# Long convolution of a hybrid block: GpSimd folds and gates in chunks during attention, and one product per tap tile gives sums and differences

## The chip, the cores and the metric

The kernel runs on one core of a Trainium2 chip, in float32 with weights and activations split in a high and a low part (three products per matrix product). The metric is the device time of one execution in microseconds. Engines: PE is TensorE, DVE VectorE, ACT ScalarE, POOL GpSimd, SP SyncE.

## The reference, cut to what matters

Two blocks of two layers each run on 256 tokens of width 1024. The change is in the second block's layer 0, which mixes global attention (256 tokens with 256 context rows) and a long convolution ("hyena") of 512 channels in two orders. Both sequences (tokens and context) pass through the convolution.

```python
def hyena_filters(n, w1, b1, w2, b2, freq, w3):
    z = hyena_positional_features(n)
    hdn = jnp.sin(fr * (z @ w1 + b1)); hdn = jnp.sin(fr * (hdn @ w2 + b2))
    filt = hdn @ w3                                   # two orders, forward and backward
    return filt.reshape(n, HYENA_ORDER, 2, HYENA_WIDTH) * decay[:, None, None, :]

def bidir_long_conv(z, h_fwd, h_bwd, d_skip):
    taps = concatenate([h_fwd, zeros_like(h_fwd[:1]), h_bwd[:0:-1]], axis=0)
    taps = taps * lax.rsqrt(jnp.sum(taps * taps, axis=0, keepdims=True) + EPS)
    y = irfft(rfft(z, n=2 * n) * rfft(taps, n=2 * n), n=2 * n)[:, :n]
    return y + z * d_skip

def hyena_branch(u, ...):
    uc = centred_depthwise_conv(u, conv_w, conv_b)
    parts = jnp.split(uc, HYENA_ORDER + 1, axis=-1); z = parts[0]
    for o in range(HYENA_ORDER):
        z = parts[o + 1] * bidir_long_conv(z, filt[:, o, 0], filt[:, o, 1], d_skip[o])
    return z

y = concatenate([y_a * silu(ag), y_b * silu(hg)], axis=-1)     # the two gates
```

## The kernel before, in words

Each engine has its own instruction list, written out by hand in program order; semaphores connect them (`filled` and `emptied` for the eight PSUM banks, named signals for the rest). An engine waits in order: whatever stands behind a waiting instruction waits too. A bank is chosen when a product is recorded: the one opened longest ago.

The attention of the layer runs in 16 pairs of units. Between two pairs TensorE projects one group of 128 features of the two sequences (`("in2f", 0, c)`, 24 products each). Groups 0 to 11 are the inputs of the convolution, c = 0 to 3 for z, 4 to 7 for the first gate, 8 to 11 for the last gate, all kept in `uc`; groups 12 to 15 are the attention gate `ag`, 16 to 19 the convolution's gate `hg`. VectorE empties a group last. It also makes the low parts of the weights (`w_low`, L1902), for which four buffers exist.

The convolution uses the symmetry of the transform: rows n and 255 - n are folded to a sum and a difference, each transformed with a half-size table (two tiles of 128, cosine and sine), and the taps likewise as forward plus backward and forward minus backward.

- GpSimd, during the attention, folds the four z groups in place with three operations each (L2733, L2735, L2737), issues the loads of the decay and of `w3` (L2740, L2742), waits for all 16 pairs and issues the Fourier tables (L2745, L2746). It then waits for all 20 groups, folds the four gate groups (L2752, L2753), multiplies the last gate with `hg` in one operation of 2048 columns (L2754), adds the squares of the second order (L2756, L2758), and makes sum and difference of its taps. Later it does the cross terms of each spectrum (L2767, L2768) and, after the first transform back, rebuilds Z for the second order (L2771, L2772).
- TensorE (the calls after `turn_z()`): transposes of z, eight products of taps (L1230, hidden layer of 64 rows by `w3`), the energy (L1238, a column sum of squares by `ones`), spectra of the filters (L1257), the skip term as one row (L1246), transforms of each sequence (`transform`, L1289), transposes of the gate (L1278), transforms back (L1297), gate rows (L1033), and then the output projection.
- VectorE first gates the attention output (L2596, 2048 columns), takes the tap products times decay (L2524), clears the first backward tap (L2527), forms the sum (L2600), adds squares (L2534, L2536), forms the difference (L2603), refines the scale (`scale_delta`, L2544), and multiplies spectra (L2585) and folded rows (L2593).
- ScalarE squares taps (L1772), takes logarithm and exponent for the first guess of the scale (L1780, L1782), copies banks (L1437) and scales the folded gate (L1805) and the last gate (L1812).

Of the kernel before, what the change touches and what calls it, by code (L numbers as in the profile page):

```python
# [30 lines left out]
P = 128  # L31
# [47 lines left out]
LATE = 2 + 5 + 1 + 2 + 6 + 4 + 3 + 2  # L79
# [5 lines left out]
def constants():  # L85
# [45 lines left out]
    parts += [np.cos(turns_fwd)[::-1], np.cos(turns_fwd), np.sin(turns_fwd)]  # L131
# [86 lines left out]
def two_blocks(nc, A, C, out):  # L218
    ctx = ExitStack()
    with ctx:  # L220
# [31 lines left out]
        hid = sb("hid", [HID, 8])  # L252
        hidden_out = sb("hidden_out", [HID, SEQ])
        hy_cols = sb("hy_cols", [P, 7, 4])
# [92 lines left out]
        gate_sides = carve(at, 4, 2, 2, P)  # L347
        all_taps = [carve([base + 4096 + 2048 * od], 2, 2, HY) for od in range(2)]
        taps_sums = [carve([28 * D], 2, HY), carve([2048], 2, HY)]
# [4 lines left out]
        hy_v, hy_t, hy_delta = (hy_cols[:, n, :] for n in range(4, 7))  # L354
# [4 lines left out]
        hyena_w2 = carve(at, HID)[0:HID, :]  # L359
        turns_of = carve(at, SEQ)[0:HID, :]  # L360
        hidden = (carve(at, SEQ)[0:HID, :], hidden_out[:, :])
        decay = carve([14336], 2, HY)
        w3 = [carve([n], HY)[0:HID, :] for n in (16384, 16384 + HY, 17408, 15360)]
# [3 lines left out]
        turns_ahead = carve([29 * D], 3, 2, P)  # L367
        y_tmp = carve([2048], 2, N4)
        y_odd = carve([q_at + 2 * D], 2, 2, P)
        Y = [carve([0], 4, HY), carve([ag_at + 2048], 4, HY)]  # L370
        G1 = carve([uc_at + 4 * N4], 2, 2, HY)
        crossed = carve([16384], 2, 2, HY)
# [98 lines left out]
        first_tap_cleared = Signal(sem("first_tap_cleared"), [(0,), (1,)])  # L471
        taps_summed = Signal(sem("taps_summed"), [(0,), (1,)])
        taps_mixed_1 = sem("taps_mixed_1")
        squares_summed_1 = sem("squares_summed_1")
        delta_scaled = Signal(sem("delta_scaled"), [(0,), (1,)])
        z_folded = sem("z_folded")
        gate_folded = sem("gate_folded")
# [5 lines left out]
        taps_mixed = sem("taps_mixed")  # L483
# [25 lines left out]
        out_gated = Signal(sem("out_gated"), [("o2",), ("y", 0, 0), ("y", 0, 1), ("y", 1, 0), ("y", 1, 1), ("y3",)])  # L509
# [83 lines left out]
        def _(pe):  # L593
# [141 lines left out]
            def hidden_product(n):  # L735

                if n == 0:
                    pe.wait_ge(hidden_loaded, 3 * 16)
# [5 lines left out]
                close_bank(mm(o[0:HID, 0:SEQ], w, x, start=True, stop=True), "f", n)  # L744
# [480 lines left out]
            def taps_products(od):  # L1225

                for d in range(2):
                    for t in range(TILES):
                        o = open_bank("tap", od, d, t)
                        ins = mm(o[:, :], hidden[1][:, t * P:(t + 1) * P], w3[2 * od + d], start=True, stop=True)  # L1230
                        close_bank(ins, "tap", od, d, t)

            def energy_product(od):
# [3 lines left out]
                for c in range(4):  # L1237
                    ins = mm(o[:, c:c + 1], work[:, c * P:(c + 1) * P], ones[:, 0:1], start=True, stop=True)  # L1238
                close_bank(ins, "energy", od)

            def delta_rows(od):

                pe.wait_ge(*delta_scaled.at(od))
# [5 lines left out]
            def filter_spectra(od, which, t):  # L1249

                if which:
                    pe.wait_ge(*(taps_mixed_1, 2) if od else (taps_mixed, 1))
                elif t == 0:
                    pe.wait_ge(*emptied("delta", od))
                o = open_bank("spec", od, which, t)
                taps = all_taps[od][:, 1, t, :] if which else taps_sums[od][:, t, :]
                close_bank(mm(o[:, :], turns_filter[:, which, t, :], taps, start=True, stop=True), "spec", od, which, t)  # L1257

            def turn_z():

                for c in range(4):
                    pe.wait_ge(z_folded, c + 1)
                    o = open_bank("zg", c)
                    for s in range(2):
                        for odd in range(2):
                            n, at = (2 * s + odd) * P, s * SEQ + (1 - odd) * P
                            ins = tr(o[:, n:n + P], uc[:, c, at:at + P], ident[:, :])
                    close_bank(ins, "zg", c)

            def turn_gate():  # L1270

                for c in range(4):
                    pe.wait_ge(gate_scaled, c + 1)
                    o = open_bank("zg", 4 + c)
                    for s in range(2):
                        for odd in range(2):
                            n = (2 * s + odd) * P
                            ins = tr(o[:, n:n + P], gate_sides[:, c, odd, s, :], ident[:, :])  # L1278
# [1608 lines left out]
```

## Time and profile before

| | us |
|---|---|
| median of 3 runs | 1485.29 (1481.9 to 1487.43) |
| profiled execution, its own time | 1483.27 |
| its span | 1481.5 |
| TensorE busy in the span | 1419.3 (96%) |
| VectorE, ScalarE, GpSimd busy | 917.6, 773.5, 152.7 |
| 1154.3 to 1218.8 us: TensorE, VectorE, GpSimd busy | 49.25, 50.69, 42.50 of 64.5 |

The span is the time on the core from the first to the last instruction; the run's own time holds 1.8 us more. A matmul of 512 float32 columns leaves two records. In a timeline, rows of one kind are merged ("x8"); the bracket at the end is the idle time of the engine before them and what ended it. [...]

### The profile page before, as it was taken

The numbers are of one execution on the slowest core, as the hardware profiler recorded it, in microseconds if no ns is written. First come the engines' busy times: TensorE is split into PE (matmuls) and PEld (weight loads), VectorE is DVE, ScalarE is ACT, GpSimd is POOL, SyncE is SP. The second block draws the span as 40 slices with busy tenths as digits, with TensorE's granted clock in tenths as the row PEclk, the third lists the DMA queues.
The fourth block names the chain that finished last, engine by engine and source line by source line (L and its number), as shares of the span: only waits on it lengthen the run. The fifth ranks groups of instructions, "written<-read, shape, count | busy, mean of one in ns | idle before, by whom it ended". The sixth has DMA issues, their size and how long they took to land.

```text
span 1481.5 us, 21298 instructions
## 1 busy us (share of the span) xinstructions
PE 1419.3 (96%) x8232; PEld 1150.1 (78%) x8232; DVE 917.6 (62%) x1618; ACT 773.5 (52%) x1281; POOL 152.7 (10%) x188
## 2 busy tenths in 40 slices
PE   7999989999999999998999999999999789999998
PEld 6887767799887787776789978787777348777776
DVE  4555668666544554566856666577553775669665
ACT  5445776455444444687445545334456322544873
POOL 6040000000000000000000000002000660132220
PEclk9999999999999999999999999999999899999999
DMA  9784326697555755332689654463223001255100
GB/s 280 253 189 121 121 90 246 180 272 212 185 185 171 281 174 169 96 130 89 238 243 250 194 181 164 167 170 86 58 80 92 25 1 57 73 164 142 58 30 29
DMA packets 183555, 220.29 MB, mean 149 GB/s; under 512 B 6667, under 2 KB 103477, under 8 KB 183456
## 3 DMA queue, kind: packets, MB, share of 16 engines
q1 hardware_dynamic: 179376, 211.65, 45.4%
q0 software_dynamic: 3040, 7.28, 2.6%
q8 instruction: 66, 1.08, 0.3%
q14 instruction: 33, 0.27, 0.1%
q10 hardware_dynamic: 1040, 0.00, 0.0%
HBM read 215.90 MB, written 3.01 MB: 148 GB/s over the span
## 4 chain that ended last, share of the span: by engine, by line
PE 41%; DVE 8%; ACT 3%; issue 2%; POOL 1%; DVEq 0%; ACTq 0%
PE bank L634 10%; PE bank L636 10%; PE bank L635 10%; PE bank L1150 2%; PE bank L1113 1%; DVE w_low L1902 1%; PE bank L1126 1%; PE bank L651 1%; DVE arena L2322 1%; PE bank L1289 1%; ACT w_high L1430 1%; PE bank L721 1%; DVE arena L2419 1%; PE bank L1309 0%; PE bank L1297 0%
## 5 line engine op out<-in xcount | busy, mean ns | idle before, releaser
L1902 DVE TENSOR_TENSOR w_low<-raw,w_high 128x1024 fp32r<-128x1024 f32 x344 | 413.4, 1213 | 296.1 <-ACT w_high L1430 292.0
L1430 ACT ACTIVATE w_high<-raw 128x1024 fp32r<-128x1024 f32 x352 | 364.8, 1046 | 327.2 <-PE bank L636 257.9
L634 PE MATMUL bank<-w_high,acts_r 128*128 128x512 f32 (+1 forms) x848 | 342.5, 404 | 19.3 <-DVE arena L2153 10.7
L636 PE MATMUL bank<-w_high,acts_r 128*128 128x512 f32 (+1 forms) x848 | 332.7, 392 | 0.0
L635 PE MATMUL bank<-w_low,acts_r 128*128 128x512 f32 (+1 forms) x848 | 332.5, 392 | 0.0
L634 PE MATMUL bank<-acts_r,w_high 128*128 128x256 f32 (+1 forms) x736 | 229.8, 312 | 1.3 <-DVE arena L2381 1.3
L636 PE MATMUL bank<-acts_r,w_low 128*128 128x256 f32 (+1 forms) x736 | 226.5, 308 | 0.0
L635 PE MATMUL bank<-acts_r,w_high 128*128 128x256 f32 (+1 forms) x736 | 225.4, 306 | 0.0
L634 PEld LDWEIGHTS bank<-w_high,acts_r 128*128 128x128 f32 x848 | 161.0, 190 | 67.1 <-DVE arena L2153 13.3
L636 PEld LDWEIGHTS bank<-w_high,acts_r 128*128 128x128 f32 x848 | 161.3, 190 | 37.2
L635 PEld LDWEIGHTS bank<-w_low,acts_r 128*128 128x128 f32 x848 | 161.6, 191 | 32.9 <-issue 0.2
L634 PEld LDWEIGHTS bank<-acts_r,w_high 128*128 128x128 f32 x736 | 139.0, 189 | 9.8 <-DVE arena L2381 1.7
L635 PEld LDWEIGHTS bank<-acts_r,w_high 128*128 128x128 f32 x736 | 139.6, 190 | 6.6
L636 PEld LDWEIGHTS bank<-acts_r,w_low 128*128 128x128 f32 x736 | 138.2, 188 | 7.6
L634 PE MATMUL bank<-w_high,hidden_r 128*128 128x512 f32 (+1 forms) x304 | 119.1, 392 | 0.0
L636 PE MATMUL bank<-w_high,hidden_r 128*128 128x512 f32 (+1 forms) x304 | 118.6, 390 | 0.0
L635 PE MATMUL bank<-w_low,hidden_r 128*128 128x512 f32 (+1 forms) x304 | 118.6, 390 | 0.0
L634 PEld LDWEIGHTS bank<-w_high,hidden_r 128*128 128x128 f32 x304 | 57.3, 188 | 13.7 <-issue 0.8
L636 PEld LDWEIGHTS bank<-w_high,hidden_r 128*128 128x128 f32 x304 | 57.2, 188 | 13.2
L635 PEld LDWEIGHTS bank<-w_low,hidden_r 128*128 128x128 f32 x304 | 57.3, 188 | 12.9
L2726 POOL DMA_DIRECT2D arena<-in_norm_final x1 | 0.6, 554 | 620.3 <-DVE arena L2215 620.3
L2257 DVE TENSOR_TENSOR arena<-arena 128x512 f32<-128x512 f32 x32 | 22.1, 692 | 39.0 <-ACT hidden_r L1624 39.0
(331 smaller groups left out, 1713.1 us busy)
## 6 DMA issues: line engine op xcount, KB each, us to landing
raw<-in_w_in SPq DMA_DIRECT2D x69, 1024.0 KB, 5.1
raw<-in_w_up SPq DMA_DIRECT2D x64, 512.0 KB, 6.9
raw<-in_w_down SPq DMA_DIRECT2D x32, 1024.0 KB, 4.9
raw<-in_w_ada SPq DMA_DIRECT2D x24, 1024.0 KB, 7.7
raw<-in_w_in SPq DMA_DIRECT2D x34, 512.0 KB, 5.1
raw<-in_w_o SPq DMA_DIRECT2D x8, 1024.0 KB, 8.0
raw<-in_w_out SPq DMA_DIRECT2D x8, 1024.0 KB, 5.0
raw<-in_w_out_c SPq DMA_DIRECT2D x4, 768.0 KB, 4.9
```

Of the source, the lines that this page charges most:

```text
L634: mm(o, lh, rh, start=start, stop=False)
L635: mm(o, lh, rl, start=False, stop=False)
L636: return mm(o, ll, rh, start=False, stop=stop)
L651: ins = mm(o[:, c:c + P], X[:, x0 + t, k * P:(k + 1) * P], scales[:, t, 0:P], start=True, stop=True)
L721: ins = mm(o[32 * j:32 * (j + 1), :], cond[:, 4 * h + j, :], w[:, j, :], start=h == 0, stop=h == 1)
L1113: ins = mm(o[side][:, 0:N4 - first], q[rows, h // 2, t * P:(t + 1) * P], k[rows, first:N4], start=n == 0, stop=n == 2)
L1126: ins = tr(o[:, n * P:(n + 1) * P], S4[:, u % 4, n * P:(n + 1) * P], ident[:, :])
L1150: mm(o[side * DH:(side + 1) * DH, 0:P], v, PT2[:, side, n * P:(n + 1) * P], start=n == 0, stop=n == len(blocks) - 1)
L1289: close_bank(mm(o[:, :], turn, Z[:, s, odd, :], start=True, stop=True), "zf", od, s, m, odd)
L1430: run(A_(high, src, ACT.Copy), (high_ready, n + 1))
L1902: run(V.tensor_tensor(low, src, high.bitcast(F32), ALU.subtract), split_done(n))
L2257: run(V.tensor_tensor(v, t, t, ALU.mult))
```

## The change

1. GpSimd folds all eight groups (z and first gate) during the attention, as sum and difference into `folded`, two operations each; chunk 0 goes to a lent place and is copied at the end. It starts when the last late head product is filled. VectorE waits for the folds once, ahead of pair 14.
2. The gating of the attention output (`gate_attention`) and of the last gate (`gate_last`) are four operations each of 512 columns on GpSimd, six of the eight ahead of the last score. VectorE's L2596 and GpSimd's L2754 are gone.
3. The hidden layer is made twice, on 128 partitions. `w3` has forward columns on the upper 64 rows and backward ones on the lower 64, negated by GpSimd for the difference. So one product gives the sum or the difference of the taps, and L2527, L2600, L2603 and GpSimd's pair for the second order are gone. The energy is half the sum of their squares.
4. The small operands of the scale stand in the energy's PSUM bank. The order changes on TensorE (second energy behind the gate's transposes, first transform back and the last filter product ahead of the gate rows), on ScalarE (spectra and gate scaling ahead of the second squares), and on VectorE (`gate_folded_rows(0)` ahead of `finish_spectra(1)`).

VectorE, where the convolution begins. Before (the second row has the taps from PSUM):

```order
L2596 TENSOR_TENSOR arena<-arena 128x2048
L2524 TENSOR_TENSOR arena<-bank,arena 128x512 x3
L2527 MEMSET arena 1x512
L2524 TENSOR_TENSOR arena<-bank,arena 128x512
L2600 TENSOR_TENSOR arena<-arena 128x1024
L2534 TENSOR_TENSOR arena<-arena 128x1024
L2536 TENSOR_TENSOR arena<-arena 128x512
L2603 TENSOR_TENSOR arena<-arena 128x1024
L2524 TENSOR_TENSOR arena<-bank,arena 128x512 x2
L2544 TENSOR_SCALAR hy_cols<-bank 128x4
```

And now:

```order
L2526 TENSOR_TENSOR arena<-bank,arena 128x512 x4
L2533 TENSOR_TENSOR arena<-arena 128x1024
L2535 TENSOR_TENSOR arena<-arena 128x512
L2526 TENSOR_TENSOR arena<-bank,arena 128x512 x2
L2544 TENSOR_SCALAR bank<-bank 128x4
```

Four taps and the two adds of squares are left ahead of the first energy.

GpSimd from the Fourier loads to the second order's squares. Before:

```order
L2745 DMA arena<-const_fourier 128x1024
L2746 DMA arena<-const_fourier 128x768
L2752 TENSOR_TENSOR arena<-arena 128x256
L2753 TENSOR_TENSOR arena<-arena 128x256
...
L2754 TENSOR_TENSOR arena<-arena 128x2048
L2756 TENSOR_TENSOR arena<-arena 128x1024
L2758 TENSOR_TENSOR arena<-arena 128x512
L2759 TENSOR_TENSOR arena<-arena 128x1024
L2761 TENSOR_TENSOR arena<-arena 128x1024
L2767 TENSOR_TENSOR arena<-arena 128x512
```

Now, from the loads of `w3`:

```order
L2747 DMA arena<-in_hy_w_2 64x512 x8
L2754 TENSOR_TENSOR arena<-arena 128x512 x2
L2768 TENSOR_SCALAR arena<-arena 64x512 x2
L2754 TENSOR_TENSOR arena<-arena 128x512
L2760 TENSOR_TENSOR arena<-arena 128x512 x3
L2775 DMA arena<-const_fourier 128x1024
L2776 DMA arena<-const_fourier 128x512
L2760 TENSOR_TENSOR arena<-arena 128x512
L2754 TENSOR_TENSOR arena<-arena 128x512
L2781 TENSOR_TENSOR arena<-arena 128x1024
L2783 TENSOR_TENSOR arena<-arena 128x512
L2789 TENSOR_TENSOR arena<-arena 128x512
```

Two operations of 512 columns are left between the Fourier loads and the squares (L2781, L2783).

TensorE around the transform of sequence 1 and the gate rows. Before:

```order
L1289 MATMUL bank5<-arena 128x512
L1278 MATMUL bank4<-ident,arena 128x128 x4
L1278 MATMUL bank6<-ident,arena 128x128 x4
L1278 MATMUL bank0<-ident,arena 128x128 x4
L1278 MATMUL bank7<-ident,arena 128x128 x4
L1289 MATMUL bank1<-arena 128x512
...
L1257 MATMUL bank1<-arena 128x512
L1033 MATMUL bank2<-ident,ada_t 128x128 x4
...
L1297 MATMUL bank6<-arena 128x512 x2
```

Now (L1237 is the energy of the second order, L1292 a transform back, L1252 a filter product, L1032 gate rows):

```order
L1284 MATMUL bank3<-arena 128x512
L1273 MATMUL bank5<-ident,arena 128x128 x4
L1273 MATMUL bank4<-ident,arena 128x128 x4
L1273 MATMUL bank6<-ident,arena 128x128 x4
L1273 MATMUL bank0<-ident,arena 128x128 x4
L1237 MATMUL bank7<-ones,arena 128x1 x4
L1284 MATMUL bank1<-arena 128x512
...
L1292 MATMUL bank1<-arena 128x512 x2
L1292 MATMUL bank2<-arena 128x512 x2
L1252 MATMUL bank3<-arena 128x512
L1032 MATMUL bank5<-ident,ada_t 128x128 x4
```

The second energy product has moved from inside the first filter products to behind the gate's transposes.

The core of the diff:

```diff
 def taps_products(od):
-    for d in range(2):
-        for t in range(TILES):
+    for odd in (1, 0):
+        for t in (0, 1):
...
-            ins = mm(o[:, :], hidden[1][:, t * P:(t + 1) * P], w3[2 * od + d], start=True, stop=True)
+            ins = mm(o[:, :], hidden[1][:, t * P:(t + 1) * P], w3[2 * od + odd], start=True, stop=True)
...
+            pe.wait_ge(rows_folded, 8)
             turn_z()
             pe.wait_ge(*sin_ready.at(1))
-            pe.wait_ge(w3_loaded, 4 * 16)
+            pe.wait_ge(w3_loaded, 8 * 16)
+            pe.wait_ge(w3_negated, 2)
...
             filter_spectra(0, 0, 1)
-            energy_product(1)
             filter_spectra(0, 0, 0)
             transform(0, 0)
             turn_gate()
+            energy_product(1)
             transform(0, 1)
             delta_rows(1)
             filter_spectra(1, 1, 0)
             filter_spectra(1, 1, 1)
             filter_spectra(1, 0, 1)
+            transform_back(0)
             filter_spectra(1, 0, 0)
             gate_rows(0, 2)
-            transform_back(0)
             transform_back(1)
```

```diff
# ScalarE
             square_taps(0)
             guess_energy(0)
+            act.wait_ge(*emptied("tap", 1, 0, 1))
+            take_spectra(0)
+            act.wait_ge(*emptied("energy", 0))
+            act.wait_ge(rows_folded, 8)
+            for c in range(4):
+                g = folded[4 + c]
+                A_(g, g, ACT.Copy, scale=hy_rn[:, 0, c:c + 1]).then_inc(gate_scaled, 1)
             square_taps(1)
-            act.wait_ge(*emptied("tap", 1, 1, 1))
-            take_spectra(0)
...
+            take_turned(G1, 4)
             guess_energy(1)
-            take_turned(G1, 4)
```

```diff
# VectorE
-            run(V.tensor_tensor(oT2, o2T, ag, ALU.mult), out_gated.by("o2"))
             dve.wait_ge(decay_loaded, 16)
+            scale_taps(0, 1)
             scale_taps(0, 0)
-            scale_taps(0, 1)
-            run(V.tensor_tensor(taps_sums[0], all_taps[0][:, 0], all_taps[0][:, 1], ALU.add))
             sum_squares()
-            run.settle()
-            run(V.tensor_tensor(all_taps[0][:, 1], all_taps[0][:, 0], all_taps[0][:, 1], ALU.subtract), (taps_mixed, 1))
-            scale_taps(1, 0)
+            scale_taps(1, 1)
             scale_delta(0)
-            scale_taps(1, 1)
+            scale_taps(1, 0)
...
             add_delta(1)
-            finish_spectra(1)
             for c in range(4):
                 dve.wait_ge(*emptied("zg", 4 + c))
             gate_folded_rows(0)
+            finish_spectra(1)
             gate_folded_rows(1)
```

```diff
# GpSimd
+            pool.wait_ge(*filled("heads", 0, 0, 3))
+            for c in range(8):
                 pool.wait_ge(*emptied("in2f", 0, c))
...
+                x, dst = uc[:, c, :].rearrange("p (s n) -> p s n", s=2), folded[c] if c else lent
+                left, right = x[:, :, 0:P], x[:, :, SEQ - 1:P - 1:-1]
+                run(G.tensor_tensor(dst[:, 0], left, right, ALU.add))
+                run(G.tensor_tensor(dst[:, 1], left, right, ALU.subtract), (rows_folded, c) if c else None)
+                run.settle()
+            run(G.tensor_copy(folded[0], lent), (rows_folded, 8))
...
+            def gate_attention(c):
+                pool.wait_ge(*emptied("in2f", 0, 12 + c))
+                pool.wait_ge(*emptied("o", 2, 4 * c + 3))
+                G.tensor_tensor(oT2[:, c, :], o2T[:, c, :], ag[:, c, :], ALU.mult).then_inc(o2_gated, 1)
+
+            def gate_last(c):
+                pool.wait_ge(*emptied("in2f", 0, 16 + c))
+                g = uc[:, 8 + c, :]
+                run(G.tensor_tensor(g, g, hg[:, c, :], ALU.mult), silu_used.by(0) if c == 3 else None)
+
+            gate_attention(0)
+            gate_attention(1)
+            pool.wait_ge(w3_loaded, 8 * 16)
+            pool.wait_ge(o2_gated, 2)
+            for od in range(2):
+                w = w3[2 * od + 1][HID:P, :]
+                G.tensor_scalar(w, w, -1.0, None, ALU.mult).then_inc(w3_negated, 1)
+            pool.wait_ge(w3_negated, 2)
+            gate_attention(2)
+            for c in range(3):
+                gate_last(c)
             for i in range(PAIRS):
                 pool.wait_ge(*filled("o", 2, i))
...
+            gate_last(3)
+            gate_attention(3)
```

## Rows read from the trace of the kernel before

**Rows 1.** The page, its first line.
```profile
span 1481.5 us, 21298 instructions
```

**Rows 2.** Waits of TensorE, 1150 to 1235 us: us in total, times, longest.
```profile
PE bank L1238 <- DVE arena L2536: 7.8, 1, 7.8
PE bank L1289 <- POOL arena L2772: 3.6, 2, 1.9
PE bank L1238 <- POOL arena L2758: 2.7, 1, 2.7
```

**Rows 3.** Timeline of TensorE: start us, us, line, operation, count, [idle before].
```profile
1154.34 7.13 PE L1230 MATMUL bank<-arena,hidden_out 64*128 64x512 f32 x16
1188.60 1.06 PE L1278 MATMUL bank<-ident,arena 128*128 128x128 f32 x8 [1.14 <-DVE hy_cols L2544]
1189.50 3.60 PE L1289 MATMUL bank<-arena 128*128 128x512 f32 x8
1197.81 3.73 PE L1033 MATMUL bank<-ident,ada_t 128*128 128x128 f32 x32
1201.38 7.03 PE L1297 MATMUL bank<-arena 128*128 128x512 f32 x16
1215.68 3.67 PE L1289 MATMUL bank<-arena 128*128 128x512 f32 x8 [1.71 <-POOL arena L2772]
```

**Rows 4.** Timeline of VectorE.
```profile
1154.71 2.81 DVE L2596 TENSOR_TENSOR arena<-arena 128x2048 f32<-128x2048 f32 x1
1157.45 2.00 DVE L2524 TENSOR_TENSOR arena<-bank,arena 128x512 f32<-128x512 f32 x3
1164.32 4.87 DVE L2536 TENSOR_TENSOR arena<-arena 128x512 f32<-128x512 f32 x1
1169.22 1.23 DVE L2603 TENSOR_TENSOR arena<-arena 128x1024 f32<-128x1024 f32 x1
1171.75 0.16 DVE L2544 TENSOR_SCALAR hy_cols<-bank 128x4 f32<-128x4 f32 x1
1208.52 2.35 DVE L2593 TENSOR_TENSOR arena<-bank,arena 128x1024 f32<-128x1024 f32 x2 [1.05 <-PE bank L1297]
```

**Rows 5.** Timeline of ScalarE.
```profile
1171.15 0.26 ACT L1780 ACTIVATE hy_cols<-bank,eps_col 128x4 f32<-128x4 f32 x1 [9.66 <-PE bank L1238]
1171.55 1.13 ACT L1772 ACTIVATE arena<-arena 128x512 f32<-128x512 f32 x2
1177.24 2.54 ACT L1805 ACTIVATE arena<-arena,hy_cols 128x512 f32<-128x512 f32 x4
```

**Rows 6.** Timeline of GpSimd.
```profile
1163.17 5.47 POOL L2754 TENSOR_TENSOR arena<-arena 128x2048 f32<-128x2048 f32 x1
1175.69 2.35 POOL L2756 TENSOR_TENSOR arena<-arena 128x1024 f32<-128x1024 f32 x1 [7.05 <-ACT arena L1772]
1178.12 1.26 POOL L2758 TENSOR_TENSOR arena<-arena 128x512 f32<-128x512 f32 x1
1210.96 3.25 POOL L2771 TENSOR_TENSOR arena<-arena 128x512 f32<-128x512 f32 x1 [0.92 <-DVE arena L2593]
```

**Rows 7.** Windows: PE, PEld, DVE, ACT, POOL busy, PEclk, DMA; and a stall.
```profile
1181.25:1184.75 3.50, 3.50 (x6) 1.38 (x5) 2.51 (x3) 0.00 (x0) 2.79 (x2) 0.51 0.01 2
1210.00:1220.00 10.00, 7.99 (x20) 3.74 (x21) 9.65 (x8) 0.00 (x0) 9.09 (x7) 1.00 0.01 2
...
216.57 0.80 PE L634 MATMUL bank<-w_high,acts_r 128*128 128x512 f32 x1 [3.91 <-DVE arena L2153]
216.57:222.25 5.68, 5.68 (x17) 4.74 (x18) 2.09 (x4) 0.69 (x2) 0.00 (x0) 0.51 0.01 3
```

**Rows 8.** The weights' splits, 1040 to 1150 us, and a window of it.
```profile
L1902 DVE TENSOR_TENSOR w_low<-raw,w_high x14: 1224/1224/1226, 1043.1 to 1148.4; 128x1024 fp32r<-128x1024 f32 x14
1100.00:1150.00 50.00, 50.00 (x314) 39.06 (x313) 21.12 (x46) 29.45 (x64) 2.64 (x5) 1.00 0.29 85
```

**Rows 9.** DMA issues, 1150 to 1170 us: size, us to landing.
```profile
arena<-const_fourier POOLq DMA_DIRECT2D x1, 384.0 KB, 4.2
```

More of the change, by code:

```diff
@@ L1237, in energy_product @@
                 for c in range(4):
-                    ins = mm(o[:, c:c + 1], work[:, c * P:(c + 1) * P], ones[:, 0:1], start=True, stop=True)
+                    ins = mm(o[:, c:c + 1], squares[od][:, 0, c * P:(c + 1) * P], ones[:, 0:1], start=True, stop=True)
                 close_bank(ins, "energy", od)
             def delta_rows(od):
-                pe.wait_ge(*delta_scaled.at(od))
+                pe.wait_ge(*emptied("energy", od))
                 o = open_bank("delta", od)
@@ L1969, in hidden_layer @@
             def hidden_layer(n):
-                a, k = hidden[n], turns_of
+                a = hidden[n]
                 dve.wait_ge(*filled("f", n))
-                run(V.tensor_scalar(a, bank("f", n)[0:HID, 0:SEQ], hid[:, n:n + 1], hid[:, 2:3], ALU.add, ALU.mult), emptied("f", n))
+                m = (HID, P)[n]
+                k = turns_of[0:m, :]
+                run(V.tensor_scalar(a, bank("f", n)[0:m, 0:SEQ], hid[0:m, n:n + 1], hid[0:m, 2:3], ALU.add, ALU.mult), emptied("f", n))
                 run.settle()
@@ L2517, in _, with scale_taps, sum_squares @@
             attention2(0)
-            def scale_taps(od, d):
-                taps = all_taps[od]
+            def scale_taps(od, odd):
                 for t in range(TILES):
-                    dve.wait_ge(*filled("tap", od, d, t))
-                    run(V.tensor_tensor(taps[:, d, t, :], bank("tap", od, d, t)[:, :], decay[:, t, :], ALU.mult), emptied("tap", od, d, t))
-                    if d and t == 0:
-                        run.settle()
-                        run(V.memset(taps[0:1, 1, 0, :], 0.0), first_tap_cleared.by(od))
-                        run.settle()
-                run.settle()
-            def sum_squares():
-                dve.wait_ge(*taps_squared.at(0))
-                run(V.tensor_tensor(work[:, 0:1024], work[:, 0:1024], work[:, 1024:2048], ALU.add))
-                run.settle()
-                run(V.tensor_tensor(work[:, 0:512], work[:, 0:512], work[:, 512:1024], ALU.add), taps_summed.by(0))
+                    dve.wait_ge(*filled("tap", od, odd, t))
+                    run(V.tensor_tensor(all_taps[od][:, odd, t, :], bank("tap", od, odd, t)[:, :], decay[:, t, :], ALU.mult),
+                        emptied("tap", od, odd, t))
+            def sum_squares():
+                q = squares[0]
+                dve.wait_ge(*taps_squared.at(0))
+                run(V.tensor_tensor(q[:, 0:2], q[:, 0:2], q[:, 2:4], ALU.add))
+                run.settle()
+                run(V.tensor_tensor(q[:, 0], q[:, 0], q[:, 1], ALU.add), taps_summed.by(0))
             def scale_delta(od):
-                y = hy_rn[:, od, :]
+                e, y = bank("energy", od), hy_rn[:, od, :]
+                v, t, delta = e[:, 0:4], e[:, 4:8], e[:, 8:12]
                 dve.wait_ge(*taps_guess.at(od))
```

172 lines of the change are left out of this document (79 added, 93 removed).

## The prediction

> **What bounds the kernel now.** I read the page first, then the list of waits on TensorE, then the timelines of the four engines between 1150 and 1240 us, where the long convolution of the second block's first layer runs. The span is 1481.5 us [rows 1], and in most of its slices TensorE is busy without a gap, so only a stage where it stands still, or runs at half clock, can give much. In the convolution it stands for 7.8 us until VectorE's second add of squares (L2536) ends, 3.6 us in two pieces until GpSimd's L2772 ends, and 2.7 us until GpSimd's L2758 [rows 2]. [...]
>
> Why L2536 is late is on VectorE's own timeline: a gating of 2048 columns (2.81 us), four products taken from PSUM, a sum of taps, the first add of squares, and then 4.87 us for an add of 512 columns [rows 4]. That add lies inside GpSimd's L2754 (1163.17 to 1168.64) [rows 6], and ends 0.55 us after it. VectorE operations that read a bank and one tile beside GpSimd are not slowed: three of L2524 take 2.00 us while GpSimd folds [rows 4]. [...]
>
> **The change, step by step.** All times are on the old trace's axis and at full clock; the clock is charged at the end. I follow TensorE from the first product of taps at 1154.34 [rows 3] to the start of the last forward transform, 1215.68 before [rows 3], since from there on nothing is altered in the order of any engine.
>
> 1. Taps to energy. The gating, the memset, the sum and L2754 are gone from here; GpSimd does the gating in four chunks, of which only the fourth and one chunk of the last gate fall behind 1154.5. Both end near 1157.2 (two of 1.26, as L2758 [rows 6]). Eight products still take 7.13 us [rows 3], so the fourth is filled at 1154.34 + 3.6 = 1157.9. VectorE takes it in 0.67 (2.00 / 3), ScalarE squares it in 0.6 (1.13 / 2) [rows 4, 5], and the two adds then have no GpSimd beside them: 1.23 as the free 1024 column L2603 [rows 4], and 0.67 as half of it with its fixed part. That is 1161.2, while TensorE is itself busy with taps to 1161.47. So the energy product starts at about 1161.5 instead of 1169.24: 7.7 us, the largest term. TensorE becomes the bound of this piece.
>
> 2. Energy to the last filter product. Energy 1.06, as eight small records take at full clock [rows 3]; ScalarE's guess 0.5 (two steps of L1780's size, 0.26 [rows 5]); VectorE's refinement 1.25 (seven operations in both versions, six deep, 0.16 each as L2544 [rows 4], with 0.05 between), now on PSUM. I price the PSUM operands at nothing, since L2544 reads PSUM already; the other bound is +1.0, six steps of twice that. The delta row may go at 1164.45 and takes as much as the energy, 1.06. Two filter products fill that wait. VectorE then takes two taps (1.3) and adds the row (0.67), so the last filter product runs from 1166.45 to 1167.35.
>
> 3. Transform of sequence 0, 3.60 [rows 3], and the gate's transposes, two times 1.06: 1173.05. In the new order the second energy product stands here.
>
> 4. Its supply is the next wait. ScalarE is free for it after the taps of bank 1 at 1165.75: two spectra copies 1.3, four scalings 2.54 [rows 5], and only then the second squares, 2 x 1.13 = 2.25 [rows 5]: 1171.9. GpSimd's adds are 2.35 and 1.26 [rows 6], and nothing of VectorE's with two SBUF inputs stands beside them: 1175.7. TensorE waits 2.7 us, the same length as before. GpSimd's own sum and difference of taps behind them (2.35 each by their columns) are gone, but the first spectra of GpSimd now queue behind this reduction: ready at 1178.4 and 1180.9, in time for the products they release.
>
> 5. TensorE alone then carries the chain: energy 1.05, transform 3.60, delta 1.05, three filter products 2.7 (0.9 each, 3.60 / 4), first transform back 3.5 (half of 7.03, [rows 3]), filter 0.9, gate rows 3.73 [rows 3], second transform back 3.5. That is 20.0, to 1195.7. VectorE's first gating of the folded rows (2.35) and two finishing pairs end at 1192.6, beside it. The first half of Z is ready then, so the first of the two old waits for L2772 (3.6 us together, [rows 2]; the second is 1.71, [rows 3]) goes.
>
> 6. The last wait stays: VectorE 2.35 [rows 4], then GpSimd 3.25 and, for the second, 1.26 [rows 6], where 3.25 holds a wait for VectorE's 2048 column split. Before, the way from the end of the last transform back (1201.38 + 7.03 = 1208.41) to 1215.68 was 7.27 [rows 3]; so 1195.7 + 7.27 = 1202.95. TensorE has a transform of 3.6 us to put there and stands for about 3.6 us.
>
> Sum at full clock: 1215.68 - 1202.95 = 12.7 us.
>
> 7. Clock. The stall of 2.7 us [rows 2] was followed by 3.5 us at half clock, one of 3.91 us elsewhere by 5.68 us, and the two of under 2 us around 1210 to 1216 by none (1.00) [rows 7]. So I charge the wait of step 4 with 3.5 / 2 = 1.7 us, which moves all of step 5. For the 3.6 us of step 6 I take 2.2, between 1.7 and 5.68 / 2 = 2.8, the middle since it lies between the two stalls. Net: 12.7 - 3.9 = 8.8 us.
>
> 8. The attention before it. GpSimd now does 16 folds, a copy, three gatings, three last gates and two negations (some 20 us in all, by 1.26 for 512 columns [rows 6]) beside 14 splits of weights, which read two SBUF tiles and take 1.22 us each [rows 8]. A split may be held by one GpSimd operation, up to 1.3 us. I take nothing: splits run in four buffers, a quarter feeds TensorE for 24 products, and TensorE is busy for 50.00 of 50 us from 1100 to 1150 [rows 8]. Bounds: 0 and 14 x 1.3 = 18 us if nothing hid it. [...]
>
> 9. Loads and waits. w3 becomes eight issues in place of four, released by the scores of pair 11, four pairs before TensorE wants the negated rows at 1154.3; with a landing of some 5 us the negations are long done. The Fourier tables are issued behind three chunks of the last gate whose inputs are ready a pair earlier, and are released by the last attention product, before 1154.3, as now; they land 4.2 us later [rows 9], by 1158.5, and are wanted at 1162.6. So nothing; if that cover of 4 us went, each us late would be a us of TensorE. The hidden layer has twice the partitions in the same columns, with two small loads and one 64x1 operation more, hundreds of us earlier: nothing.
>
> **The time.** Profiled run 1483.27 us for the span of 1481.5, and 2.0 under the median 1485.29. I move the median: 1485.29 - 8.8 = 1476.5 us.
>
> **The rivals.** (a) The clock stays high at both waits: 12.7 us, 1472.6. For: a TensorE that is busy to the edge of a short stall; against: the 2.7 us stall sufficed [rows 7]. (b) Both waits cost 5.7 us of half clock as after 3.91 us, 2.85 each: 12.7 - 5.7 = 7.0, 1478.3, within 0.5%. (c) Small waits on PSUM operands and semaphores that I priced at nothing, or step 4 longer: the second squares stand behind six ScalarE operations, so each delay there reaches TensorE whole; 3 us give 1479.5. (d) Slower: GpSimd in the attention. If VectorE's split is held at each of 14 quarters by a full 1.3 us and this reaches TensorE, 18.2 us are lost against 8.8 won: 1494.7. It decides when more than 0.63 us per split (8.8 / 14) gets through. Against it: TensorE is busy without a gap there [rows 8], and a late split has to outlast the buffered quarters. (e) The change does not do what it says, GpSimd still meeting VectorE's adds: L2536 keeps its 4.87 us, the first term is 4.2 us shorter, 1480.7.
>
> **Chances.** Forecast 0.50; (a) 0.16; (b) 0.12; (c) 0.12; (d) 0.05; (e) 0.05. A measurement of this kernel can tell about 0.5%, 7.4 us (three runs spread over 5.5). The forecast's own spread of 2 us puts a little of it within that: faster 0.64, same 0.31, slower 0.05. Range 1470 to 1483.5: it takes in (a), (b), (c) and (e), and leaves (d) out.
>
> **What would show it.** Right: energy starts within 0.3 us of the last tap product; L2535 takes near 0.7 us; two TensorE waits over 2 us are left, on the second energy product and on the last transform, each followed by a clock of 0.5; the last transform starts about 50 us after the first tap product instead of 61.3; no wait for splits in the attention. Wrong: a wait on a w_low split or on w3 before the taps, a second energy product more than 4 us late, or a stretch from the first tap product of over 54 us.

## The result, and the profile after

The kernel after took 1465.93 us (median of four runs, 1464.02 to 1468.37) against 1483.60 of before in the same session (1481.84 to 1487.43). The ratio is 0.9874 with a 95% interval of 0.9855 to 0.9892: 17.7 us faster, where the prediction had 8.8 and a range that ended at 1470.

```profile
span 1462.2 us, 21305 instructions
```

The span answers to [rows 1]; it is 1.8 us under that execution's own time, 1464.02. TensorE's timeline in the convolution answers to [rows 3]; columns are start, busy time, engine, line, operation, tiles, shape and count, with the idle time before it and what ended it in brackets. The eight tap products are the 16 records of its first row.

```profile
1145.74 7.03 PE L1229 MATMUL bank<-arena,hidden_out 128*128 128x512 f32 x16
1152.77 1.05 PE L1237 MATMUL bank<-ones,arena 128*128 128x1 f32 x8
...
1158.42 3.60 PE L1284 MATMUL bank<-arena 128*128 128x512 f32 x8
...
1166.71 1.05 PE L1237 MATMUL bank<-ones,arena 128*128 128x1 f32 x8 [2.95 <-POOL arena L2783]
1167.63 5.38 PE L1284 MATMUL bank<-arena 128*128 128x512 f32 x8
...
1188.35 3.60 PE L1284 MATMUL bank<-arena 128*128 128x512 f32 x8
1195.83 5.37 PE L1284 MATMUL bank<-arena 128*128 128x512 f32 x8 [3.88 <-POOL arena L2794]
```

The energy product (L1237) starts the moment the tap products (L1229) end: the 7.8 us of [rows 2] are gone. Two waits of over 2 us are left, on the second energy product and on the last transform (L1284), and each is followed by a transform of 5.4 us in place of 3.60. The granted clock in these places answers to [rows 7] (columns: stretch, its length, busy time and count of TensorE, of its weight loads, VectorE, ScalarE and GpSimd, then the granted clock of TensorE as a share of full speed, the DMA share and GB/s):

```profile
1168.76:1172.18 3.42, 3.42 (x5) 1.34 (x5) 3.02 (x7) 0.00 (x0) 2.79 (x3) 0.53 0.01 2
1172.20:1190.00 17.80, 17.59 (x70) 9.66 (x69) 8.93 (x11) 7.82 (x11) 7.45 (x6) 0.99 0.00 0
...
1196.50:1200.00 3.50, 3.50 (x6) 1.40 (x5) 3.16 (x4) 0.00 (x0) 3.50 (x4) 0.54 0.02 5
```

VectorE and GpSimd, answering to [rows 4] and [rows 6]:

```profile
1150.77 1.23 DVE L2533 TENSOR_TENSOR arena<-arena 128x1024 f32<-128x1024 f32 x1 [0.70 <-ACT arena L1772]
1152.03 0.69 DVE L2535 TENSOR_TENSOR arena<-arena 128x512 f32<-128x512 f32 x1
...
1190.92 2.28 DVE L1908 TENSOR_TENSOR acts_r<-arena,acts_r 128x2048 fp32r<-128x2048 f32 x1
```

```profile
1146.06 1.27 POOL L2760 TENSOR_TENSOR arena<-arena 128x512 f32<-128x512 f32 x1 [0.30 <-DVE arena L2366]
1147.30 1.27 POOL L2754 TENSOR_TENSOR arena<-arena 128x512 f32<-128x512 f32 x1
1162.96 2.36 POOL L2781 TENSOR_TENSOR arena<-arena 128x1024 f32<-128x1024 f32 x1 [14.40 <-ACT arena L1772]
...
1191.09 3.24 POOL L2793 TENSOR_TENSOR arena<-arena 128x512 f32<-128x512 f32 x1 [5.83 <-DVE arena L2597]
```

GpSimd is idle from 1148.6 to 1163.0, so the add of squares that took 4.87 us takes 0.69 (L2535). From the first tap product to the last transform it is 1195.83 - 1145.74 = 50.09 us; before it was 61.34. The prediction had 48.6, with 1.7 of clock 50.3. So this piece gives 11.25 us, as forecast; of them 1.7 are lost again in the last transform itself (5.37 us where it took 3.67), which leaves about 9.5.

The rest stands ahead of the convolution: the first tap product starts at 1145.74 instead of 1154.34 [rows 3], 8.6 us earlier, after work that the change does not edit. Both traces have 8232 records of TensorE's products; the 6480 ahead of the first tap product are the same in kind and order. Laid side by side, the one after gains a little in nearly every long row of products. In such a row, 240 products of 512 columns without a gap, the starts of the first and of the operation behind the last are 56.23 us apart before and 56.00 after. In the up projection of the second block, 600 records that are mostly products of 256 columns, they are 72.06 and 69.00 us apart.

### The profile page after: what moved, and what is told of

The parts are those of the page before. It is cut to its first block, busy times and chain, and to the rows that moved or that the text cites. A ratio compares the mean times of both kernels' runs of the same rounds, so it can differ in the third digit from the quotient of the medians.

```text
span 1462.2 us, 21305 instructions
## 1 busy us (share of the span) xinstructions
PE 1406.9 (96%) x8232; PEld 1140.0 (78%) x8232; DVE 903.5 (62%) x1613; ACT 773.1 (53%) x1282; POOL 153.1 (10%) x199
## 3 DMA queue, kind: packets, MB, share of 16 engines
q10 hardware_dynamic: 1040, 0.00, 0.0%
## 4 chain that ended last, share of the span: by engine, by line
PE 36%; DVE 10%; ACT 3%; issue 2%; DMA 1%; POOL 1%; SPq 0%; DVEq 0%; ACTq 0%
PE bank L633 9%; PE bank L635 9%; PE bank L634 9%; DVE w_low L1901 2%; PE bank L1149 2%; PE bank L1112 1%; PE bank L1125 1%; ACT w_high L1427 1%; DVE arena L2323 1%; DMA raw<-in_w_up 1%; PE bank L650 1%; PE bank L1284 1%; DMA raw<-in_w_ada 1%; DVE arena L2329 1%; DVE arena L2420 1%
```

## The experiments

Two theories were left for these 8.6 us. Theory L: the diff makes the tile `hy_cols` two columns of four smaller, since the scale's operands moved to PSUM. So the arena, the one large tile that lies behind it in SBUF and holds nearly all working tiles, moves 32 bytes down in every partition, from byte 106464 to 106432; its place sets how fast products follow each other. Theory E: an accident of one execution.

**The two kernels again.** No edit.

> The kernel before, unaltered, for a second profiled execution. Theory L (the place of the working tiles in SBUF, which the change moved 32 bytes down, sets the pace of back-to-back products): products of 256 columns again follow each other every 120.0 ns on average and those of 512 columns every 234.3 ns, as in the first profile; the first product of taps starts at 1154 us within 1.5. Theory E (the pace is an accident of one execution, and so is the time won ahead of the convolution): the pace differs from 120.0 in some stages, by 2 ns or more, and the first product of taps lies several us from 1154. Time 1483 to 1487 by both.

> The kernel after, unaltered, for a second profiled execution. Theory L: 256 column products every 117.8 ns, dropping to 113.3 in the up projection of the second block, 229.3 ns for 512 columns in the attention, and the first product of taps near 1145.7. Theory E: another pace, and the first product of taps between 1148 and 1154. By both the piece from the first product of taps to the last forward transform takes 50 us within 1.7, since half a clock stretch more or less is 1.7. Time 1464 to 1468.

Measured: 1482.97 us (ratio to before 0.9994, 0.9981 to 1.0007) and 1466.91 (0.9879, 0.9860 to 0.9898). The 240 products take 56.23 and 56.00 us again, the piece from taps to last transform 63.02 and 50.06. The first tap product is at 1156.80 and 1146.31. For the kernel before this is 2.5 us from the first profile, more than the 1.5 expected, and 1.7 of it is half clock: 23.9 us at the lower clock ahead of it in place of 20.5, and a stretch at half clock costs half its length (after's transform at 1167.63 took 1.78 us longer than 3.60 with 3.42 us at a granted 0.53). One thing did not repeat: the 600 records took 72.08 and 71.27 us, so the 69.00 of the first profile, where the interval fell to 113.3 ns part of the way through and then stayed there, belongs to that execution; in this one it was 117.8. That part of theory L's expectation was missed. The rest repeated: theory E falls.

**The change with the arena where it was.**

```diff
-        hy_cols = sb("hy_cols", [P, 5, 4])
+        hy_cols = sb("hy_cols", [P, 7, 4])
```

> The kernel after with the small tile of columns kept at its old size, so that every working tile lies 32 bytes higher, where it lay before. Theory L: the unforecast part goes away: pace back to 120.0 and 234.3 ns, first product of taps near 1153, time 1472 to 1474. Theory E: nothing that the address does, 1464 to 1468. Theory O (something else of the changed program, such as the smaller table of constants or the order of loads): 1464 to 1468 with the first product of taps near 1146.

Measured: 1475.57 us (1475.09 to 1477.98), ratio 0.9944 (0.9928 to 0.9959); first tap product at 1155.29, 240 products in 56.23 us, 600 records in 72.08. The paces ahead of the convolution are those of before, and what is left of the gain, 8.2 us, is near the 8.8 of the prediction. In this profile the piece to the last transform is 51.24 us and not 50.1, with 7.3 us of half clock in it in place of 3.4. The other 9.1 us (1475.57 less the 1465.9 and 1466.9 of after, whose mean is 1466.4) went away with 32 bytes of address. The expected first tap product (1153) was two us off, the time of 1472 to 1474 a little low. Theory O, something else of the changed program, falls for the kernel after.

**The kernel before, arena lower.** A first attempt made `hid` 16 bytes smaller. The sizes of the tiles in these kernels add up to the distances given below only with every tile at a multiple of 32 bytes; by that sum it moved nothing:

```diff
-        hid = sb("hid", [HID, 8])
+        hid = sb("hid", [HID, 4])
```

> The kernel before with one small tile 16 bytes a partition smaller, so that every working tile lies 32 bytes lower, where it lies after the change. Theory L: 256 column products every 117.8 or 113.3 ns, first product of taps near 1147, time 1476 to 1478. Theories E and O: 1482 to 1487, first product of taps near 1154.

Measured: 1484.83 us (ratio 1.0004, 0.9995 to 1.0013), 56.23 and 72.08 us: a third profile of the kernel before, and no evidence on the theories, since the words "lies 32 bytes lower" were wrong. The second attempt moved it:

```diff
-        hid = sb("hid", [HID, 8])
+        hid = sb("hid", [P, 8])
...
-        hy_cols = sb("hy_cols", [P, 7, 4])
+        hy_cols = sb("hy_cols", [P, 6, 4])
...
-        hy_v, hy_t, hy_delta = (hy_cols[:, n, :] for n in range(4, 7))
+        hy_t, hy_v, hy_delta = hid[:, 4:8], hy_cols[:, 4, :], hy_cols[:, 5, :]
```

> The kernel before with the one change of address that the change makes by the way: one of its seven small columns moves into a free part of another small tile, so that the arena with all working tiles starts at byte 106432 of a partition (a multiple of 64) in place of 106464 (32 over one). Theory A (a start at a multiple of 64 bytes lets products of TensorE follow each other faster): 256 column products every 118 ns or less, first product of taps near 1146, time 1473 to 1477 (the 1483.8 of before less the 8.7 to 9.2 us that the same 32 bytes are worth in the kernel after). Theory O (something else of the changed program is needed as well): 1482 to 1487, 120.0 ns.

Measured: 1477.28 us (1474.44 to 1478.05), ratio 0.9958 (0.9943 to 0.9973), first tap product at 1146.92, the 240 products in 56.00 us and the 600 in 71.09. That is just above the 1473 to 1477 expected, and below theory O's range. The place makes the kernel before faster too; whether the multiple of 64 is the reason was still open.

**Other places.** In both, an unused tile is cut down and stands right ahead of the arena.

```diff
-        small = sb("small", [P, 64])
...
+        small = sb("small", [P, 56])
         arena_cols = 30720
```

> The kernel after with an unused tile cut down and put right ahead of the arena, which then starts at byte 106400, again 32 over a multiple of 64. Theory A: 1474 to 1478, 256 column products every 120.0 ns. Theory B (the lower the arena lies, the faster, or only its old place is bad): 1464 to 1468.

The same with 48 in place of 56:

> As the last, with the arena at byte 106368, a multiple of 64 and of 128. Theory A: 1464 to 1468. Should 128 bytes count as well, less, with 256 column products below 117.8 ns in all stages. Theory B: 1464 or less. An effect of just the one place 106432: 1474 to 1478.

Measured: 1467.16 us (ratio 0.9896, 0.9882 to 0.9911) at byte 106400, and 1456.88 (0.9821, 0.9806 to 0.9835) at 106368. Theory A falls (106400 is no multiple of 64, and is as fast as 106432), and so does the one lucky place; 1456.88 is faster than every expectation but theory B's "1464 or less".

**The weights moved too.** Two unused tiles of 32 bytes stand ahead of the split weights and behind them, and `small` with 48 columns ahead of the arena keeps that at 106432.

```diff
+        ahead = sb("ahead", [P, 8])
         w_high = ctx.enter_context(nc.sbuf_tensor("w_high", [P, SPLITS, QUARTER], F32R))
         w_low = ctx.enter_context(nc.sbuf_tensor("w_low", [P, SPLITS, QUARTER], F32R))
+        behind = sb("behind", [P, 8])
```

> The kernel after with the arena at byte 106432 as it is, but the two tiles of split weights 32 bytes higher, at 32 over a multiple of 64. If what counts is that every tile TensorE reads starts at a multiple of 64: slower than 1466 by 5 us or more. If only the arena counts: 1464 to 1468.

Measured: 1469.05 us (0.9907, 0.9891 to 0.9924), by neither expectation. Its 600 records take 70.45 us, near the 70.72 of the arena at 106400 and not the 71.27 of the place it kept; its products of 512 columns in the attention follow each other every 233.1 ns, as at 106400 (233.2) and not as in after (229.3). In both the distance from `w_high` to the arena is 57120 bytes. That gave theory D, the distance between the two tiles that a product reads. The next kernel has the same two unused tiles, and `small` with 40 columns.

> The kernel after with the arena at byte 106400 and the tiles of split weights at 49312 and 65696, all of them 32 over a multiple of 64, so that the distance from weights to arena is a multiple of 128 again, as in the run with the arena at 106368. Theory D (the distance between the two tiles that a product reads, counted modulo 128, sets the pace): 512 column products of the attention and the up projection of 256 columns go as in that run, first product of taps near 1137, time 1454 to 1459. Theory A2 (each tile for itself should start at a multiple of 64): 1467 or more.

Measured: 1456.40 us (0.9811, 0.9792 to 0.9831), first tap product at 1137.06, 240 products in 54.43 us: the figures of 106368, at addresses that are all 32 over a multiple of 64. A2 falls. Here are the first and last product of the 240 and what stands behind them, first from the kernel after with the arena at its old place (distance 57184), then with it at 106368 (57088):

```profile
385.73 0.40 PE L633 MATMUL bank<-w_high,hidden_r 128*128 128x512 f32 x1
...
441.73 0.40 PE L635 MATMUL bank<-w_high,hidden_r 128*128 128x512 f32 x1
441.96 0.49 PE L663 MATMUL bank<-ident,X 128*128 128x128 f32 x3
```

```profile
383.06 0.40 PE L633 MATMUL bank<-w_high,hidden_r 128*128 128x512 f32 x1
...
437.26 0.39 PE L635 MATMUL bank<-w_high,hidden_r 128*128 128x512 f32 x1
437.49 0.38 PE L663 MATMUL bank<-ident,X 128*128 128x128 f32 x2
```

The record of each product takes the same 0.39 or 0.40 us in both, longer than the 0.23 us to the start of the next, so the records overlap. The pace is only in the starts: 441.96 - 385.73 = 56.23 us and 437.49 - 383.06 = 54.43, 234.3 and 226.8 ns a product.

**The period, and the kernel before.** Arena at 106240 (`small` with 16 columns), and the kernel before with the arena at 106368 (the second attempt above, and `small` with 48).

> The kernel after with the arena at byte 106240, 128 bytes lower than in the run at 106368. If the distance counts modulo 128: the same paces, 119.9 ns for 256 columns and 227.3 for 512, time 1454 to 1459. If 256 bytes is the period: other paces, and another time by 5 us or more.

> The kernel before with the arena at byte 106368. Theory D (the distance to the weights, modulo 128, sets the pace in any version): 512 column products every 227.3 ns instead of 234.1, first product of taps near 1137 instead of 1154, time 1464 to 1469, that is less than the kernel after at its own place could be told from. If the distance counts only together with something of the change: above 1475.

Measured: 1467.26 us (0.9895, 0.9878 to 0.9912) with 55.77 and 72.01 us: a distance 128 bytes shorter is another case, so "modulo 128" falls. Theory B, the lower the faster, falls with it: this is the lowest place of all. And 1466.79 us (0.9882, 0.9866 to 0.9899) for the kernel before: with no line of its work changed it is as fast as the kernel after, although its convolution still takes 61.15 us. Its first tap product, at 1142.30, is later than the 1137 expected, with 23.9 us of half clock ahead of it where the kernel after had 10.2 at that place. All distances together; the last column but one is the mean interval of 512 column products in the last 580 records ahead of the first tap product, all worked out from start times:

```
distance   240 products  600 records  attention    runs
             us            us           ns
57184        56.23         72.1         233.5        before (3 profiles), after at the old place
57152        56.00         70.9-71.3    229.3        after (again), before at 106432, the three kernels below
57120        56.00         70.5-70.7    233.1-233.2  after at 106400, after with weights moved
57088        54.43         72.1         228.1-228.2  after at 106368, both moved, before at 106368, the last kernel below
56960        55.77         72.0         232.6        after at 106240
```

Where a distance was reached by different addresses, or by the other kernel, the figures agree within 0.4 us; the one exception is the 69.00 of after's first profile. Two distances can share a column, but no two share all three. Whether the pace repeats with some period (256 bytes or more would fit), or not at all, these five distances can't tell.

The clock is not the cause of this order. With half of the time at the lower clock taken off, the first tap product is at 1144.0 to 1145.1 us for 57184, 1137.9 to 1141.5 for 57152 (1137.2 in after's first profile), 1138.6 and 1138.9 for 57120, 1130.0 to 1132.2 for 57088 and 1141.6 for 56960. The time at the lower clock ahead of it does not follow the distance: in the four profiles at 57088 it is 10.2, 10.2, 20.5 and 23.9 us.

**The largest term of the prediction.** GpSimd's work put back beside VectorE's adds.

```diff
-            gate_attention(2)
-            for c in range(3):
-                gate_last(c)
...
-            gate_last(3)
-            gate_attention(3)
+            gate_attention(2)
+            gate_attention(3)
+            for c in range(4):
+                pool.wait_ge(*emptied("in2f", 0, 16 + c))
+            run(G.tensor_tensor(uc[:, 8:12, :], uc[:, 8:12, :], hg, ALU.mult), silu_used.by(0))
```

> The kernel after, with two chunks of the attention's gating and the last gate as one GpSimd operation of 2048 columns behind the Fourier tables, so that it stands beside VectorE's adds of squares, as before the change. Theory of step 1 (such an add waits for the GpSimd operation to end): GpSimd is busy from 0.3 us after the first product of taps for 2 x 1.27 + 5.47 = 8.0 us, VectorE's first add of squares ends 1.23 us behind that, the energy product starts 10.2 us after the first product of taps instead of 7.0, and the last transform 3.2 us later, with 1.7 more if the clock falls: 53.3 to 55.0 us after the first product of taps, time 1469 to 1471. Rival (the add ran slowly for another reason and GpSimd is free to work beside it): energy stays at 7.0, time 1464 to 1468.

Measured: 1471.88 us (0.9906, 0.9880 to 0.9931), 5.5 us more than the mean of after and just above the 1469 to 1471 expected. The energy product starts 8.93 us behind the first tap product, not at 7.0 as the rival had it and not at 10.2. VectorE, GpSimd and TensorE of that kernel:

```profile
1153.16 3.12 DVE L2533 TENSOR_TENSOR arena<-arena 128x1024 f32<-128x1024 f32 x1 [0.70 <-ACT arena L1772]
```

```profile
1150.67 4.52 POOL L2778 TENSOR_TENSOR arena<-arena 128x2048 f32<-128x2048 f32 x1
```

```profile
1148.13 7.03 PE L1229 MATMUL bank<-arena,hidden_out 128*128 128x512 f32 x16
1157.06 1.39 PE L1237 MATMUL bank<-ones,arena 128*128 128x1 f32 x8 [1.90 <-DVE arena L2535]
1158.31 3.76 PE L1252 MATMUL bank<-arena 128*128 128x512 f32 x4
1162.01 1.86 PE L1245 MATMUL bank<-ident,hy_cols 128*1 128x128 f32 x8
```

The add of 1024 columns takes 3.12 us instead of 1.23 and ends 1.09 us behind the end of GpSimd's operation (1155.19). The theory of step 1, that such an add waits for the GpSimd operation to end, fits this kernel. L2526, which reads a bank and one tile, takes 0.69 us beside the same operation (at 1150.91 and 1151.77), as in after. The size was mis-stated in the expectation: the operation took 4.52 us and not 5.47, and the wait is 1.90 us and not 3.2. The clock made up for it: the four filter records behind it take 3.76 us in place of 1.96, and the piece to the last transform is 1204.96 - 1148.13 = 56.83 us, above the 53.3 to 55.0 expected. That is 6.7 us more than in after for 1.9 us of collision; the rest is half clock, 13.7 us of it in the piece in place of 3.4.

**The first of the two waits left.**

```diff
+            transform(0, 1)
             energy_product(1)
-            transform(0, 1)
-            delta_rows(1)
             filter_spectra(1, 1, 0)
             filter_spectra(1, 1, 1)
             filter_spectra(1, 0, 1)
+            delta_rows(1)
             transform_back(0)
```

> The kernel after with TensorE's second transform of the first order put ahead of the second energy product, and the second row of deltas behind the three filter products that don't need it. By the reading that the 2.96 us wait for GpSimd's L2783, with its 3.4 us at half clock, was on the path: the wait goes, the last transform starts 45.5 us after the first product of taps instead of 50.1, time 1461 to 1463. Rival (the second transform back and VectorE's products then wait for the same sums, so that it is only moved): 48.5 us or more, 1464 to 1468.

Measured: 1463.10 us (0.9854, 0.9835 to 0.9873), 47.02 us from tap to last transform, where 45.5 were expected and 48.5 or more by the rival. The wait is gone, and so is the half clock behind it (together 4.7 us), but 1.85 us came back as new waits for VectorE, which TensorE now reaches earlier:

```profile
1173.25 1.03 PE L1245 MATMUL bank<-ident,hy_cols 128*1 128x128 f32 x8 [0.75 <-DVE arena L2589]
...
1181.79 2.05 PE L1032 MATMUL bank<-ident,ada_t 128*128 128x128 f32 x16 [1.10 <-DVE arena L2572]
...
1194.60 6.39 PE L1284 MATMUL bank<-arena 128*128 128x512 f32 x8 [3.89 <-POOL arena L2794]
```

**The second wait as well.** ScalarE's and VectorE's halves of the split move ahead:

```diff
             act.wait_ge(o2_gated, 4)
+            take_high(A_(oT2r[:, 0], oT2, ACT.Copy), "o2")
             take_spectra(1)
...
+            dve.wait_ge(*filled("spec", 1, 0, 0))
+            take_low(oT2r, slice(None), oT2, low_ready.by("o2"), "o2")
             gate_folded_rows(1)
-            take_low(oT2r, slice(None), oT2, low_ready.by("o2"), "o2")
```

> As the last, and ScalarE's and VectorE's split of the gated attention (L1816, L1908) taken before the second gating of folded rows, where both engines stand idle, so that GpSimd's L2793 does not wait for it. By the reading that L2793 takes 3.24 us only because it waits for the split: it takes 1.27, the last wait on TensorE is 1.5 us instead of 3.9, and the last transform starts 43.5 us after the first product of taps; time 1458 to 1461. Rival (another engine is as late): the last wait stays over 3 us, time as of the last kernel.

Measured: 1459.00 us (0.9829, 0.9813 to 0.9845), as expected, and 45.02 us where 43.5 were expected. GpSimd's operation and TensorE's last transform there:

```profile
1190.52 1.27 POOL L2793 TENSOR_TENSOR arena<-arena 128x512 f32<-128x512 f32 x1 [6.70 <-DVE arena L2596]
```

```profile
1193.30 3.67 PE L1284 MATMUL bank<-arena 128*128 128x512 f32 x8 [1.88 <-POOL arena L2794]
```

L2793 takes 1.27 us, not 3.24. The wait is half as long (1.88 us, 1.5 expected), and the transform behind it runs at full clock.

**The better order at the better place.** The last kernel with the arena at 106368.

> The kernel with the new order of products and the earlier split, with the arena at byte 106368, 57088 above the split weights, a multiple of 128. The two gains are in different stages and should add: 1459.0 less the 9.5 that this place gave to the kernel after (1466.4 to 1456.9): 1449.5, between 1447 and 1452; last transform 45 us after the first product of taps. Rival (the two share something): 1453 or more.

Measured: 1448.70 us (1446.66 to 1450.72), ratio 0.9765 (0.9748 to 0.9782); 45.02 us in the convolution and 54.43 for the 240 products. The two gains add. It beats before by 35 us (1483.96) and after by 18 (1466.4).

## Why the prediction was wrong

Its steps 1 to 7 came out nearly as written; the time was wrong for something that no step contains.

- Step 1: energy at 7.2 us behind the first tap product by the prediction, 7.03 measured, L2535 0.69 us. Putting the collision back made it 8.93.
- Steps 2 and 3: the last filter product was to end, and the first transform to start, 13.0 us behind (1167.35 - 1154.34); it started at 12.68 (1158.42 - 1145.74).
- Step 4: ready at 21.4 us, with a wait of 2.7; measured 20.97 and 2.95.
- Step 5: 20.0 us of TensorE; from the energy product at 1166.71 to the last transform but one at 1188.35, whose place is the end of the second transform back, it is 21.64, of which 1.78 is the half clock (5.38 - 3.60).
- Step 6: a way of 7.27 us and a wait of 3.6; measured 7.48 and 3.88, with L2793 at 3.24 beside the split L1908, as said.
- Step 7: 1.7 and 2.2 us; measured 1.78 and 1.77 (5.37 - 3.60). The first size had a stall of the same length behind it; the second, the middle between two stalls, was an estimate that came out near. Rivals (a), no half clock, (b), 2.85 us each, (c), 3 us of small waits, and (e), the collision staying, did not happen here.
- Step 8: the attention costs nothing. With the arena at its old place the first tap product is at 1155.29, between the 1154.27 and 1156.80 of three profiles of before; with the half clock taken off, 0.2 to 1.0 us behind them. Rival (d), 18.2 us, fell.

The step that failed is the sum: 1485.29 - 8.8 moves the median by the convolution alone, and steps 8 and 9 put everything ahead of the first tap product at nothing. Step 8 asks only whether GpSimd slows the splits, step 9 only about loads and the hidden layer, and "All times are on the old trace's axis". So it took for granted that 1100 us of unedited products would keep their pace. The diff has the cause in one line, `hy_cols` from seven to five, and the working gave it no term.

Measured, that term is 9.1 us in the kernel after (1475.57 against 1466.4; 8.7 with the run of the same session alone) and 5.5 in the kernel before (1482.83 against 1477.28). Up to the first tap product after's second profile is 1155.29 - 1146.31 = 8.98 us ahead of the one at the old place. Of these, 5.6 are the pace itself and 3.4 are half clock: 20.5 us of it against 13.7, at the same four places (about 216, 590, 686 and 1010 us), each stretch worth half its length. Whether the half clock has to do with the place is not shown; at 57088 it goes either way, as said above. So the part of the term that the runs pin to the place is the pace, and the clock's part may be chance.

Without the term the prediction stands: 1475.57 measured for the change at the old place, 1476.5 predicted. With both kernels at the same distance the change gives 8.2 us at 57184, 10.9 at 57152 (1477.28 to 1466.4) and 9.9 at 57088 (1466.79 to 1456.88), where 8.8 were forecast.

The working took for granted that the place of the arena costs nothing. The runs here show that the distance between the two tiles that a product reads counts, by 3.2% between the extremes (56.23 against 54.43 us); which reads or writes meet there, if any, is not shown.

## What to carry to other kernels

When an edit changes the size or order of tiles, list the address of every large tile before and after, and treat a moved one as an edit of every product that reads it. Compare start times of the k-th product in both traces before explaining anything by the edited section. And where a kernel is bound by TensorE, trying a few distances between the weights and the other operand costs one line: here it took 17 us off the kernel before (1483.96 to 1466.79), more than the 8 to 11 that the change gives at a fixed place.

## What had not been expected of the hardware

- Products of 512 columns in an unbroken row follow each other every 226.8 to 234.3 ns, by the distance in SBUF between the weights' tiles and the arena. Which distance is best depends on the form: of the five, 57088 bytes is the fastest for 512 columns and among the slowest for 256 (120.0 ns, against 116.7 at 57120). Why the distance counts (by the two reads, or by another engine's write into one of the tiles), and whether the roles of the tiles matter, is not shown.
- The same kernel went through a row of 256 column products at 113.3 ns in one profile and at 117.8 in the next, at the same addresses. So the distance is not all that sets the pace; what else does is not shown.
- A wait of 1.90 us was followed by half clock (a granted 0.50 from 1158 to 1162 us, 3.76 us for filter records that take 1.96), and one of 1.88 us in another kernel by none (1.00 from 1193.3 to 1197.5, 3.67 for a transform): length alone doesn't decide it.
